# Head norms of two attentions: the inverse roots from a bit-level guess on VectorE and Newton steps on GpSimd

**Profile.** The page is one execution under the profiler, slowest core; times in us unless marked ns, Lnnn a source line. Parts: engine busy times, 40 slices in busy tenths (PEclk is TensorE's granted clock), DMA queues, the critical chain, the costliest instruction groups (busy, mean ns, idle before and its releaser), DMA issues.

```text
span 2987.5 us, 36065 instructions
## 1 busy us (share of the span) xinstructions
PE 2875.9 (96%) x14312; PEld 2407.0 (81%) x14312; DVE 1858.2 (62%) x2615; ACT 1204.7 (40%) x1810; POOL 68.9 (2%) x44
## 2 busy tenths in 40 slices
PE   8999999999999999999999977899999999999998
PEld 6888878887788888888778856788887888888887
DVE  4148766625766666666641277577457777777774
ACT  3144454634433323334331265776433333333432
POOL 0002210010000000000000000000000000000000
PEclk9999997999999999999999988888999999999999
DMA  4111220032211111113121100000211111111122
GB/s 169 50 36 57 79 99 1 6 123 78 106 56 50 51 57 52 50 54 127 50 92 57 37 14 10 22 1 1 92 43 42 50 57 57 47 53 57 56 93 85
DMA packets 47831, 172.99 MB, mean 58 GB/s; under 512 B 5648, under 2 KB 6160, under 8 KB 47664
## 3 DMA queue, kind: packets, MB, share of 16 engines
q1 hardware_dynamic: 47664, 170.68, 17.1%
HBM read 145.23 MB, written 25.43 MB: 57 GB/s over the span
## 4 chain that ended last, share of the span: by engine, by line
PE 87%; DVE 8%; ACT 3%; issue 2%; DMA 0%; SPq 0%; DVEq 0%; ACTq 0%
PE PS L295 14%; PE PS L297 14%; PE PS L299 14%; PE PS L1598 8%; PE PS L1599 8%; PE PS L1600 8%; PE PS L483 2%; PE PS L485 2%; PE PS L484 2%; PE PS L1186 2%; PE PS L706 2%; PE PS L1156 1%; PE PS L1171 1%; PE PS L3118 1%; DVE H L2790 1%
## 5 line engine op out<-in xcount | busy, mean ns | idle before, releaser
L289 DVE TENSOR_TENSOR w_lo<-w_raw,w_hi 128x1024 fp32r<-128x1024 f32 x93 | 117.1, 1262 | 203.1 <-ACT w_hi L283 203.1
L1598 PE MATMUL PS<-u_hi_f,w_hi 128*128 128x512 f32 x624 | 242.7, 389 | 0.0
L1599 PE MATMUL PS<-u_lo_f,w_hi 128*128 128x512 f32 x624 | 242.7, 389 | 0.0
L1600 PE MATMUL PS<-u_hi_f,w_lo 128*128 128x512 f32 x624 | 242.7, 389 | 0.0
L1547 ACT ACTIVATE w_hi<-weight_sums 128x512 fp32r<-128x512 f32 x156 | 98.1, 629 | 356.0 <-DVE weight_sums L1568 197.1
L283 ACT ACTIVATE w_hi<-w_raw 128x1024 fp32r<-128x1024 f32 x93 | 97.6, 1054 | 263.4 <-PE PS L485 136.5
L295 PE MATMUL PS<-f_ah,w_hi 128*128 128x512 f32 x640 | 197.1, 389 | 0.1
L297 PE MATMUL PS<-f_al,w_hi 128*128 128x512 f32 x640 | 197.0, 389 | 0.0
L299 PE MATMUL PS<-f_ah,w_lo 128*128 128x512 f32 x640 | 197.0, 389 | 0.0
L1553 DVE TENSOR_TENSOR w_lo<-w_raw,w_hi 128x512 fp32r<-128x512 f32 x205 | 137.3, 688 | 92.9 <-ACT w_hi L1547 92.9
L1598 PE MATMUL PS<-f_T_hi,w_hi 128*128 128x512 f32 x468 | 182.8, 390 | 1.9 <-issue 1.9
(11 more groups left out here) (447 smaller groups left out, 6612.4 us busy)
## 6 DMA issues: line engine op xcount, KB each, us to landing
w_raw<-in_weights SPq DMA_DIRECT2D x215, 512.0 KB, 3.6
H<-in_x_t SPq DMA_DIRECT2D x16, 512.0 KB, 4.3
h_kept<-H SPq DMA_DIRECT2D x16, 512.0 KB, 5.1
H<-h_kept SPq DMA_DIRECT2D x16, 512.0 KB, 6.7
stick_kept<-stick_stage SPq DMA_DIRECT2D x12, 512.0 KB, 2.8
mixer<-stick_kept SPq DMA_DIRECT2D x9, 512.0 KB, 6.8
p_kept<-p_stage SPq DMA_DIRECT2D x8, 512.0 KB, 4.0
p_pp<-p_kept SPq DMA_DIRECT2D x8, 512.0 KB, 8.1
```

What stands on the lines that cost most here:

```text
L289: dve.tensor_tensor(self.w_lo[i][:], self.w_raw[i][:], self.w_hi[i][:].bitcast(F32), ALU.subtract).then_inc(*self.s("w_lo").up(g))
L1598: pe.matmul(out, hi[:, self.chunk(k)], rh, start=opens and k == 0, stop=False, skip_group_check=True)
L1599: pe.matmul(out, hi[:, self.chunk(k)], rl, start=False, stop=False, skip_group_check=True)
L1600: mm = pe.matmul(out, lo[:, self.chunk(k)], rh, start=False, stop=k == 3, skip_group_check=True)
```

**Starting point.**

| what | us |
|---|---|
| median of 3 runs (lowest to highest) | 2970.58 (2965.74 to 2973.03) |
| the profiled execution, its own time | 2988.82 |
| its span in the profile | 2987.5 |
| TensorE busy, whole span | 2875.9 (96%) |
| VectorE busy | 1858.2 (62%) |
| ScalarE busy | 1204.7 (40%) |
| GpSimd busy | 68.9 (2%) |
| from 1725 to 1895 (differential attention): TensorE, VectorE, ScalarE busy of 170.0 | 138.86, 118.75, 104.30 |
| from 1925 to 2090 (MLA attention): TensorE, VectorE, ScalarE busy of 165.0 | 152.03, 122.78, 114.16 |

**Reference program.**

```python
def rms_norm(x, g):
    y = x * lax.rsqrt(jnp.mean(x * x, axis=-1, keepdims=True) + EPS)
    return y * g
...
def mla_group(...):
    q = rms_norm(q, q_g)          # 8 heads, 96 wide
    k = rms_norm(k, k_g)
...
def diff_group(...):
    q = rms_norm(dq.reshape(b, s, DIFF_HEADS, 2, DIFF_QK), q_g)   # 4 heads, 2 maps, 64 wide
    k = rms_norm(dk.reshape(b, s, DIFF_HEADS, 2, DIFF_QK), k_g)
    ...
    o = rms_norm(from_blocks(o), out_g) * (1.0 - lam_init)        # 128 wide
```

**Modification.** All inverse roots of the head norms (4 differential preparations, 8 MLA preparations, 4 differential outputs) leave ScalarE. VectorE, right after the sums, computes the mean and a first guess of its inverse root from the bits, and GpSimd improves the guess in three Newton steps of four operations each, with a wait on the operation before at each. GpSimd's program takes the norms in one fixed order. The roots of the other norms stay as they were.

```diff
@@ -9,6 +9,8 @@
 F32 = mybir.dt.float32
 F32R = mybir.dt.float32r
 U8 = mybir.dt.uint8
+I32 = mybir.dt.int32
+RSQRT_BITS = 0x5F3759DF
 ACT = mybir.ActivationFunctionType
 ALU = mybir.AluOpType
 AX = mybir.AxisListType
@@ -216,6 +218,9 @@
         self.df_out_norm = at("df_out_norm", [P, TT], o + 512)
         self.df_gq, self.df_lam, self.df_nlam = (at(n, [P, w], o + 640 + 64 * i) for i, (n, w) in enumerate(
             (("df_gq", 1), ("df_lam2", 2), ("df_nlam", 1))))
+        root = lambda name, n, offset: at(name, [P, 3, n], 4096 * 54 + offset)
+        self.df_root, self.out_root, self.mla_root = root("df_root", 4 * TT, 0), root("out_root", TT, 512), root(
+            "mla_root", 2 * TT, 1024)
         self.df_staged = [tile(f"df_staged{i}", 47 + i) for i in range(2)]
         self.df_mask = at("df_mask", [P, P], 4096 * 51 + 512, F32R)
         o = 4096 * 33
@@ -348,6 +353,36 @@
         dve = self.nc.vector
         dve.wait_ge(*self.s("root").at(tag))
         dve.reciprocal(r, r).then_inc(*self.s("rinv").up(tag))
+
+    def dve_rsqrt_start(self, tag, sums, tmp, dim):
+
+        dve, step = self.nc.vector, self.s("norm_guess")
+        mean, bits, guess = (tmp[:, i] for i in range(3))
+        dve.tensor_scalar(mean, sums, 1.0 / dim, EPS, ALU.mult, ALU.add).then_inc(*step.up(tag, "mean"))
+        dve.wait_ge(*step.at(tag, "mean"))
+        dve.tensor_scalar(bits.bitcast(I32), mean.bitcast(I32), 1, None, ALU.logical_shift_right).then_inc(
+            *step.up(tag, "half"))
+        dve.wait_ge(*step.at(tag, "half"))
+        dve.tensor_scalar(guess.bitcast(I32), bits.bitcast(I32), RSQRT_BITS, -1.0, ALU.subtract, ALU.mult).then_inc(
+            *step.up(tag, "guess"))
+
+    def pool_rsqrt(self, tag, out, tmp):
+
+        pool, step = self.nc.gpsimd, self.s("norm_rsqrt")
+        mean, square, guess = (tmp[:, i] for i in range(3))
+        pool.wait_ge(*self.s("norm_guess").at(tag, "guess"))
+        for n in range(3):
+            pool.tensor_tensor(square, guess, guess, ALU.mult).then_inc(*step.up(tag, n, "square"))
+            pool.wait_ge(*step.at(tag, n, "square"))
+            pool.tensor_tensor(square, square, mean, ALU.mult).then_inc(*step.up(tag, n, "product"))
+            pool.wait_ge(*step.at(tag, n, "product"))
+            pool.tensor_scalar(square, square, -0.5, 1.5, ALU.mult, ALU.add).then_inc(*step.up(tag, n, "correction"))
+            pool.wait_ge(*step.at(tag, n, "correction"))
+            if n < 2:
+                pool.tensor_tensor(guess, guess, square, ALU.mult).then_inc(*step.up(tag, n, "guess"))
+                pool.wait_ge(*step.at(tag, n, "guess"))
+            else:
+                pool.tensor_tensor(out, guess, square, ALU.mult).then_inc(*step.up(tag))
 
     def act_statistics(self, tag, out):
         self.act_statistics_root(tag)
@@ -2437,6 +2472,17 @@
         h, t = n // TT, n % TT
         return h, t if h % 2 == 0 else TT - 1 - t
 
+    def flat(self, norms):
+        return norms[:].rearrange("p a b -> p (a b)")
+
+    def pool_norms(self):
+        for h in range(DIFF_H):
+            self.pool_rsqrt(("diff", h), self.flat(self.df_norms), self.df_root)
+        for h in range(MLA_H):
+            self.pool_rsqrt(("mla", h), self.flat(self.mla_norms), self.mla_root)
+            if 0 <= h - 2 < DIFF_H:
+                self.pool_rsqrt(("diff out", h - 2), self.df_out_norm[:], self.out_root)
+
     def groups(self, ap, c=64):
         return ap.rearrange("p (g c) -> p g c", c=c)
 
@@ -2514,9 +2560,6 @@
         act.activation(staged[1], res[:, h + 4, :], ACT.Square).then_inc(*self.s("df_squares").up(h, 1))
         yield
         yield
-        act.wait_ge(*self.s("df_squares_summed").at(h))
-        self.act_root(("diff", h), self.df_norms[:], self.df_norms[:], 64)
-        yield
 
     def act_diff_parts(self, h):
         act = self.nc.scalar
@@ -2539,10 +2582,11 @@
             summed = dve.tensor_reduce(self.df_norms[:, n, :], self.groups(staged[n]), AX.X, ALU.add)
             if n:
                 summed.then_inc(*self.s("df_squares_summed").up(h))
+                dve.wait_ge(*self.s("df_squares_summed").at(h))
+                self.dve_rsqrt_start(("diff", h), self.flat(self.df_norms), self.df_root, 64)
             yield
         yield
-        self.dve_rinv(("diff", h), self.df_norms[:])
-        dve.wait_ge(*self.s("rinv").at(("diff", h)))
+        dve.wait_ge(*self.s("norm_rsqrt").at(("diff", h)))
         for n in range(2):
             rb = self.df_norms[:, n, :].unsqueeze(2).to_broadcast([P, 2 * TT, 64])
             dve.tensor_tensor(self.groups(staged[n]), self.groups(res[:, h + 4 * n, :]), rb, ALU.mult).then_inc(
@@ -2570,10 +2614,6 @@
             act.wait_ge(*self.s("df_out_summed").at(h - 1))
         act.activation(self.df_squares[:], self.res[:, h, :], ACT.Square).then_inc(*self.s("df_out_squares").up(h))
         yield
-        yield
-        act.wait_ge(*self.s("df_out_summed").at(h))
-        self.act_root(("diff out", h), self.df_out_norm[:], self.df_out_norm[:], P)
-        yield
 
     def dve_diff_normed(self, h):
         dve = self.nc.vector
@@ -2582,10 +2622,11 @@
             dve.wait_ge(*self.s("df_normed").at(h - 1))
         dve.tensor_reduce(self.df_out_norm[:], self.groups(self.df_squares[:], P), AX.X, ALU.add).then_inc(
             *self.s("df_out_summed").up(h))
+        dve.wait_ge(*self.s("df_out_summed").at(h))
+        self.dve_rsqrt_start(("diff out", h), self.df_out_norm[:], self.out_root, P)
         yield
         yield
-        self.dve_rinv(("diff out", h), self.df_out_norm[:])
-        dve.wait_ge(*self.s("rinv").at(("diff out", h)))
+        dve.wait_ge(*self.s("norm_rsqrt").at(("diff out", h)))
         o3 = self.groups(self.res[:, h, :], P)
         dve.tensor_tensor(o3, o3, self.df_out_norm[:].unsqueeze(2).to_broadcast([P, TT, P]), ALU.mult).then_inc(
             *self.s("df_normed").up(h))
@@ -3034,8 +3075,6 @@
         yield
         if h:
             yield
-        act.wait_ge(*self.s("mla_sums").at(h, 0))
-        self.act_root(("mla", h), self.mla_norms[:], self.mla_norms[:], MLA_QK)
         yield
 
     def act_mla_prepare(self, h):
@@ -3059,11 +3098,12 @@
         dve.tensor_tensor(norms[:, 1, :], norms[:, 1, :], self.kr_sq[:], ALU.add)
         dve.wait_ge(*self.s("mla_squares").at(h, 0))
         dve.tensor_reduce(norms[:, 0, :], xq3, AX.X, ALU.add).then_inc(*sums.up(h, 0))
+        dve.wait_ge(*sums.at(h, 0))
+        self.dve_rsqrt_start(("mla", h), self.flat(norms), self.mla_root, MLA_QK)
         yield
         if h:
             yield
-        self.dve_rinv(("mla", h), norms[:])
-        dve.wait_ge(*self.s("rinv").at(("mla", h)))
+        dve.wait_ge(*self.s("norm_rsqrt").at(("mla", h)))
         rb = lambda n, d: norms[:, n, :].unsqueeze(2).to_broadcast([P, TT, d])
         dve.tensor_tensor(xk3[:, :, 0:MLA_NOPE], k3, rb(1, MLA_NOPE), ALU.mult)
         dve.tensor_tensor(xk3[:, :, MLA_NOPE:MLA_QK], self.kr[:], rb(1, MLA_ROPE), ALU.mult).then_inc(
@@ -3320,6 +3360,7 @@
     def pool_program(self):
         self.pool_hgrn()
         self.pool_out1()
+        self.pool_norms()
 
 
 def build_program(nc, known, a, gains_at, out):
```

**Predicted.** It took TensorE to bound long query blocks and waits through TensorE, VectorE and ScalarE short ones. A gain of 8 us less a loss of 6 left 2 us gained: 2968 us, no measurable change, range 2953 to 2985.

**After the run.** The kernel needs nearly the same time, 0.33% more.

The changed kernel takes 2976.96 us (median of 20 runs) against 2968.21 us for the kernel before (20 runs): a ratio of 1.0033 with a 95% interval of 1.002 to 1.0046, so it is slower: by 8.8 us in the medians, by 6 to 14 us by the interval. One of the 20 runs of the changed kernel was a slow one of 6486.07 us, which the ratio leaves out; without it the median is 2976.49 us. The profiled execution of before lies some 20 us above its kernel's median, with a lower granted clock early in the program (0.92 between 400 and 800 us, where after it is 0.97), far from the change; the two spans are therefore not compared, stretches around the change are.

What follows compares the result with a forecast made beforehand.

Steps and rivals of the forecast that it cites:

- GpSimd's price: On GpSimd, twelve dependent operations a root: about 0.17 us each, 0.3 us with the wait, 4.3 us from sums to roots.
- long blocks hide it: In both attention stages, where query blocks are long, busy TensorE hides what ScalarE does beside it; no size given.
- The way to the slower side: Small GpSimd operations cost 0.5 us with wait, 6 us a root; kernel about 2988 us; slower by over 0.3%: chance 0.23.
- I put the loss at 6 us: Late roots from GpSimd in heads with short blocks and the first MLA head cost 6 us in all.
- a small difference to the reciprocal: On VectorE, three guess operations of some 0.17 us each replace one reciprocal of about 0.25 us.
- the 1.5 us of the prediction: Differential output root, taken by GpSimd after the MLA root, comes 1.5 us late on VectorE in two short-block heads.
- booked with 1 to 2 us: The first MLA head, like the remaining heads with short blocks, loses about 1 to 2 us.
- I put the gain of all at 8 us: Taking table loads and roots off ScalarE in all preparations frees 8 us, most of them having little in the chain.
- two loads of 1.28 us in the chain of waits: First differential head prepared inside the loop: Sqrt and Exp table loads plus a 0.3 us root, about 2.9 us freed.
- one ring: With short query blocks, the step is waits through TensorE, VectorE and ScalarE; only there can the change move the end.

**Why the prediction was wrong.**

The prediction was 2968 us and no change that can be measured, a gain of 8 us against a loss of 6. The kernel became 8.8 us slower, 0.29% by the medians and 0.33% by the ratio of the runs, where the prediction drew the line of a measurable change at 0.3%. The time lies in the stated range, the direction does not: the range was wide enough to hold it, and the sum that it was set around was wrong in both its terms.

**The main cause.** VectorE must have each inverse root at a fixed place in its order, two steps after the sums (at once for MLA head 0), and GpSimd delivers it through twelve dependent operations, one every 0.30 us; for the outputs of the differential heads the queue is 24 long, because the MLA root goes first. VectorE stands idle before the root, and the next block's maximum stands behind it. Nearly the whole loss lies in the MLA stretch, the time from the first to the last of the eight sums of MLA squares: 178.0 us before, 187.5 after. With one Newton step instead of three the kernel took 0.8 us less than the kernel before (2966.59 against 2967.37), where the change takes 8.8 us more. With the root given out after one step, and GpSimd still doing the other eight operations, the MLA stretch that the change had lengthened by 9.5 us came back to 0.3 us below the kernel before. A wait is a loss only where the work turns on VectorE: for the root of the first differential head it stands 3.9 us in the changed kernel, and the sums of the first and second differential heads are 47.3 us apart in both.

**What was right: GpSimd's price, for the MLA roots.** It was extrapolated from long operations as 0.17 us for 16 elements and 0.3 us with the wait, 4.3 us from sums to root. Measured are 0.20 to 0.22 us and 0.30 us; in the preparation of MLA head 3 the sums end at 1950.73 and the root at 1954.91, 4.2 us later. Also right was that long blocks hide it: where the preparation runs beside them, between the sums of heads 2 and 3, 4 and 5, and 6 and 7, the changed kernel is as long as the one before to 0.1 us. The way to the slower side that it named, a price of 0.5 us an operation, is not what happened: the price held for the MLA roots, and the time was lost all the same.

**Failed: "I put the loss at 6 us".** This term failed whichever way it is measured. Added to the kernel before, the guess alone cost 5.1 us, and the eight GpSimd operations that three Newton steps need beyond one cost another 9.5 (from -0.8 to +8.8 us): together 14.6 us. Counted from the kernel before without its table loads, which is 2.1 us faster than with them, the change is some 11 us slower. Three things lie behind it. The prediction booked the late roots head by head but the guess on VectorE only as a small difference to the reciprocal that it replaces (three operations of 0.17 us for one of 0.25 us). They do not stand at the same place: the guess comes right after the sums, before the maximum of that step, the reciprocal came two steps later. A wait was also longer: in a head with short blocks VectorE stands 2.07 us for the output root, against the 1.5 us of the prediction, mostly because the twelve operations of that root took 4.46 us and not 3.6 (two of them were stretched beside VectorE's multiplications, to 0.70 and 0.79 us). And the preparation of MLA head 0, booked with 1 to 2 us, became 3.3 us longer (from 20.7 to 24.1 us between its sum and that of head 1); VectorE is idle there for 3.6 us before the root comes, where it waited 2.2 us for ScalarE. The prediction's own parts, two heads at 1.5 us and three places at 1 to 2 us, add to 6 to 9 us, of which it took the lower end.

**Failed: "I put the gain of all at 8 us".** With ScalarE's roots kept but their table loads gone, the kernel before took 2965.24 us, 2.1 us less, and the interval holds zero. The prediction read two loads of 1.28 us in the chain of waits and booked them, with the root, as 2.9 us freed. But the chain names only one path. In the differential head whose chain it had read, TensorE's scores beside the loads ended as late, and without the loads the steps there are as long as before to 0.01 us. The loads are 29 us of ScalarE's work (1204.7 us busy before, 1175.5 without them); the time sees about 2. That is the loads alone. Beside the guess, with the roots taken off ScalarE and the reciprocals off VectorE as well and four GpSimd operations put in for each, the gain was 5.9 us (from +5.1 to -0.8 us), so by these two measures the term is 2 to 6 us and not 8.

**Where my first theory fell.** After the result I held the guess and the waits for two losses of some 7 us each that add up. Taking everything off VectorE, with GpSimd doing thirteen operations, was to bring nearly all of the first back and brought nothing: +9.4 us. What VectorE saves it spends waiting for the same chain (15.3 us of waits for MLA and output roots against 11.2). So the guess has no price of its own: 5.1 us beside ScalarE's roots, none while the root is late, and with one Newton step the kernel that has it is no slower than the kernel before.

**What stays open.** Why ScalarE's part is worth 5.9 us beside the guess, where its table loads alone are worth 2.1, was not followed: the roots and the reciprocals, which stayed when the loads went, may account for it, or the two parts standing in one ring. With the root given out after one step the time is 2.3 us above the kernel before, with an interval of -0.9 to +10.4 us, so that the whole loss is gone is shown for the MLA stretch and not for the time. The differential stage is 3.4 us shorter in the profile after. It goes with the granted clock there and appears as well in a kernel that keeps ScalarE's roots; whether the timed executions have it is not shown. In two kernels that are slower or the same (the guess added, the loads removed) the MLA stretch agrees with the time, not the sum of both stages.

**What to carry to other kernels.**

Moving a small calculation to an idle engine pays only if the chain of its operations, with every wait and with what is queued ahead of it, is shorter than the time until the consumer's turn; count operations times start-to-start distance, not busy time. An in-order engine that waits for it holds up all that stands behind. Before booking what a chain of waits shows as a gain, look for what ran beside it: here another path was as long to 0.01 us and took over at once. And a piece of work can have one price alone and another beside the rest, as the guess has here (5.1 us and nothing): measure the parts together as well as one by one.

**What the hardware showed.**

GpSimd's operations are stretched while VectorE runs operations with two inputs from SBUF. An operation of 8 elements takes 0.20 us alone, 0.70 us beside a VectorE multiplication of 0.68 us in the changed kernel (beside MLA head 2), and in the kernel that gives the root out after the first Newton step up to 1.06 us, beside a multiplication of 1.21 us. Beside a VectorE sum of 1024 columns, which has one input, it is not stretched: 0.21 to 0.22 us during the 1.21 us from 1951.26 in the changed kernel. For the four output roots this makes chains of 4.37 to 4.46 us, where the MLA roots, of twice the elements, take 3.5. These are lines of the timeline of the kernel that gives the root out early:

```profile
1956.30 0.96 DVE L3114 TENSOR_TENSOR H<-mla_q,mla_norms 128x768 f32<-128x768 f32 x1
1956.41 0.91 POOL L378 TENSOR_TENSOR out_root<-ones 128x8 f32<-128x8 f32 x1
1957.18 1.21 DVE L2634 TENSOR_TENSOR mixer<-mixer,df_out_norm 128x1024 f32<-128x1024 f32 x1
1957.39 1.06 POOL L380 TENSOR_TENSOR out_root<-out_root,ones 128x8 f32<-128x8 f32 x1
```

Both GpSimd operations end 0.06 us after the VectorE operation that ran when they began. VectorE's operations are not longer for it: the multiplication of 768 columns has a mean of 954 ns in the change and 951 ns before. The Trainium skill, "Trainium Architecture — The Big Picture", section "What this means for kernel authors", says that of the engines only VectorE and GpSimd contend in SBUF, for a shared port pair that is locked as a whole rather than shared. The trace agrees on GpSimd's side (0.20 us becoming up to 1.06 us); a VectorE operation held up by GpSimd is not seen in these rows.
